# Splitting attention scores by 64 rows, and values in quarters ahead of the turns, in a hybrid decoder step

## The chip, the cores and the metric

The kernel runs on one core of a Trainium2 chip. The metric is the device time of one execution in microseconds. Engines are named as in the profile: PE is TensorE's matmul, PEld its weight load, DVE VectorE, ACT ScalarE, POOL GpSimd, SP SyncE.

## The reference

One step of a one-layer decoder: 1024 prompt tokens and 8 x 4 sample tokens, width 1024. After a modulated RMS norm come sparse attention in three branches (compressed, selected, window) with 8 query heads in 2 key/value groups of head size 64, a state-space branch, sigmoid gates, an MLP and a final norm. The change is in the prompt's attention. With 1024 tokens there are 16 blocks of 64 keys and 16 are selected, so the selected branch sees every earlier key.

```python
def attend_shared(q, k, v, dist, mask, table):
    s = jnp.einsum('ngrtd,nsgd->ngrts', q, k).astype(jnp.float32) + shared_bias(table, dist)
    p = masked_softmax(s, mask)
    return jnp.einsum('ngrts,nsgd->ngrtd', p.astype(v.dtype), v), p

# window branch: mask = (dist >= 0) & (dist <= WINDOW), WINDOW = 512
# selected branch: the same softmax over the keys of the chosen blocks
# compressed branch: keys and values are 32-token blocks, every 16 tokens, put through a small MLP
o = g_cmp * o_cmp + g_slc * o_slc + g_win * o_win
```

## The kernel before

The step is a chain of stages with a barrier of all engines behind each: inputs, norm, state space, projections, compression, `stage_prompt` (the prompt's attention), `stage_decode` (the samples'), and the tail with the large matmuls. The diff touches `stage_prompt` alone.

`stage_prompt` works through 8 blocks `qb` of 128 queries, and 17 units in each. Unit 0 is the compressed branch for all 8 heads. Then, for each pair `rp` of heads, come 4 units of the selected branch (`SLC`: keys 0 to the block's end, up to 1024) and 4 of the window branch (`WND`: up to 640 keys); a unit is one head of one group g. A unit passes through the engines like this:

- PE, `scores(u)`: 128 queries by n keys. Full fp32 accuracy comes from two products of a rounded type. `q_stack` holds on the group's own 64 rows the rounded queries, on the other 64 their remainders; `k_stack` holds the rounded keys on both halves, so the first product (line 1500) gives rounded times rounded plus remainder times rounded. The second (line 1503) multiplies the same `q_stack` by `k_lo`, which holds the keys' remainders on the group's 64 rows and zeros on the other 64. Over 512 keys each product is two matmuls.
- DVE adds the bias in PSUM (1703, 1705) and takes the row maxima (1708); ACT takes the exponential into `pr`, a ring of `NPR` buffers (1672); DVE takes reciprocals per pair of units (1727, 1728); POOL scales by them and the gate (1609).
- PE, `turn(v)`: transposes the 128*128 tiles of `pr` into one of two PSUM banks (1520), ACT copies them to `weights_slc` or `weights_win` (1645). `free_bank` waits for the copy of two uses ago.
- PE, `values(chunk)`: for a group of four units, products of the turned weights with the values (1542), two matmuls of 64 columns of the array for each tile of 128 keys.

All engines run programs written out in one order. PE's step s is `scores(s)`, then `turn(s - 4)`, then in some steps the late modulation (`ada_products`, line 86, in the step where unit 2, 6, 10 or 14 of a block is turned, and `ada_sums`, line 92, two steps later), which takes a transpose bank too, then the value chunks that are due. ACT's step is: the copies of s - 4, the modulation's copies, and then the exponential of s. POOL also prepares the next block's `q_stack`, `k_stack` and `k_lo` after units 4, 6 and 8. The score banks are two pairs (from block 4 on), freed by the exponentials.

Of the kernel before, what the change touches and what calls it, by code (L numbers as in the profile page):

```python
# [7 lines left out]
ALU = mybir.AluOpType  # L8
ACT = mybir.ActivationFunctionType
F32 = mybir.dt.float32  # L10
F32R = mybir.dt.float32r
# [4 lines left out]
P = 128  # L16
D = 1024
KD = D // P
T = 1024
# [5 lines left out]
HQ, G, R, HD = 8, 2, 4, 64  # L25
# [51 lines left out]
NC9 = 1 + NSEQ  # L77
# [12 lines left out]
def ada_sums(pe, out, partial, e):  # L90

    return pe.matmul(out, partial, e.condsum, start=True, stop=True)
# [1264 lines left out]
CMP, SLC, WND = range(3)  # L1357
# [15 lines left out]
def stage_prompt(nc, e):  # L1373
# [2 lines left out]

    U = list(prompt_units())
    NU, PER = len(U), 1 + 4 * R
    LAG, NPR = 4, 4
    SMALL = 512 // P  # L1380
    is_cmp = lambda u: u % PER == 0
    tiles = [HQ if is_cmp(u) else U[u][5] // P for u in range(NU)]
# [25 lines left out]
    chunks, finished = {}, {}  # L1408
    for qb in range(TB):
        chunks.setdefault(qb * PER + 1, []).append((qb, None, CMP, 0, 1))  # L1410
        for k in range(R):
            rp, br = k // 2, (SLC, WND)[k % 2]
            last = qb * PER + 4 * (k + 1)
            n = tiles[last]
            for x in range(2):
                chunks.setdefault(last + 2 + 2 * x, []).append((qb, rp, br, n * x // 2, n * (x + 1) // 2))
    for v in range(NU + 5):
        for qb, rp, br, t0, t1 in chunks.get(v, ()):
            if br == CMP or t1 == tiles[qb * PER + (4 * (2 * rp + br))]:
                finished[qb, rp, br] = len(finished) + 1  # L1420
    with ExitStack() as c:
        sb = lambda n, s, d=F32: c.enter_context(nc.sbuf_tensor(n, s, d))
# [8 lines left out]
        qx, kx = sb("q_swapped", [P, R, P]), sb("k_swapped", [P, 2, P])  # L1431
        qxh = sb("q_swapped_hi", [P, R, P], F32R)
        qst = sb("q_stack", [P, 2, R, G, P], F32R)
        klo = sb("k_lo", [P, 2, G, T], F32R)
        kst = sb("k_stack", [P, 2, G, T], F32R)
        q_loaded, k_loaded, q_hi, q_ready, k_hi, k_ready, k_cleared = (sem(n) for n in ("q_loaded", "k_loaded", "q_hi", "q_ready", "k_hi", "k_ready", "k_cleared"))
        (gates_turned, gates_kept, scores_done, dve_chain, maxima_done, exps_done, reciprocals_done, scaled, cmp_scaled, turned, turned_kept,
         values_done, outputs_kept) = (sem(n) for n in (
            "gates_turned", "gates_kept", "scores_done", "dve_chain", "maxima_done", "exps_done", "reciprocals_done", "scaled", "cmp_scaled", "turned",
            "turned_kept", "values_done", "outputs_kept"))  # L1440
        wada = sb("wada_late", [P, 2, KD, P])
        partial = sb("ada_partial", [P, P])
        ada_loaded = [sem(f"ada_loaded{i}") for i in range(2)]
        block = c.enter_context(nc.Block())
        bank, ps = e.bank, e.ps
# [28 lines left out]
        @block.tensor  # L1474
        def _(pe):
            for tb in range(TB):
                mm = pe.transpose(bank[7][:, tb * 24:(tb + 1) * 24], e.gates[:, tb * P:(tb + 1) * P], e.ident[0:24, 0:24])
            mm.then_inc(gates_turned, 1)
            for x in range(10):
                pe.matmul(bank[x % 4], e.ident, e.bt[:, 2 * (x % 4):2 * (x % 4) + 2, :].rearrange("p h c -> p (h c)"), start=True, stop=True)  # L1480
            pe.wait_ge(gates_kept, 1)

            def scores(u):
                qb, r, br, g, lo, n = U[u]
                if freed_by[u]:
                    pe.wait_ge(exps_done, freed_by[u])
                if br == CMP:
                    w = n // HQ
                    for i in range(HQ):
                        g, r = i % G, i // G  # L1490
                        h = slice(g * HD, (g + 1) * HD)
                        mm = pe.matmul(cmp_score(u)[:, g, r * w:(r + 1) * w], e.qT[h, r, qb * P:(qb + 1) * P], e.kcp[h, 0:w], start=True, stop=True)
                    mm.then_inc(scores_done, 1)
                    return
                if u % PER == 1:
                    pe.wait_ge(q_ready, 2 * (qb + 1))
                    pe.wait_ge(k_ready, 2 * (qb + 1))
                for a in range(0, n, 512):
                    m = min(512, n - a)
                    pe.matmul(score(u)[:, a:a + m], qst[:, qb % 2, r, g, :], kst[:, br - 1, g, lo + a:lo + a + m], start=True, stop=False)  # L1500
                for a in range(0, n, 512):
                    m = min(512, n - a)
                    mm = pe.matmul(score(u)[:, a:a + m], qst[:, qb % 2, r, g, :], klo[:, br - 1, g, lo + a:lo + a + m], start=False, stop=True)  # L1503
                mm.then_inc(scores_done, 1)

            def free_bank(x):
                if x >= 2:
                    pe.wait_ge(turned_kept, x - 1)
                return bank[4 + x % 2]

            def turn(u):
                n = U[u][5] // HQ if is_cmp(u) else P
                if is_cmp(u):
                    pe.wait_ge(cmp_scaled, u // PER + 1)
                else:
                    pe.wait_ge(scaled, scaled_after(u))
                for y in range(-(-tiles[u] // 4)):
                    b = free_bank(number["turn", u, y])
                    for t in range(4 * y, min(4 * y + 4, tiles[u])):
                        mm = pe.transpose(b[0:n, (t % 4) * P:(t % 4 + 1) * P], pr[:, u % NPR, t * n:(t + 1) * n], e.ident)  # L1520
                    mm.then_inc(turned, 1)

            def values(chunk):
                qb, rp, br, t0, t1 = chunk
                if t0 == t1:
                    return
                o = outp(qb)
                if br == CMP:
                    w = U[qb * PER][5] // HQ
                    pe.wait_ge(turned_kept, turned_after[qb * PER])  # L1530
                    if qb >= 2:
                        pe.wait_ge(outputs_kept, qb - 1)
                    for g in range(G):
                        mm = pe.matmul(o[g * HD:(g + 1) * HD, 0:R * P], e.vcp[0:w, 2 * g * HD:2 * g * HD + HD], ptc[0:w, g * R:(g + 1) * R, :], start=True, stop=False, skip_group_check=True)
                    mm.then_inc(values_done, 1)
                    return
                last = qb * PER + 4 * (2 * rp + br)
                lo, n = U[last][4] // P, tiles[last]
                pe.wait_ge(turned_kept, turned_after[last])
                for t in range(t0, t1):  # L1540
                    for g in range(G):
                        mm = pe.matmul(o[g * HD:(g + 1) * HD, 2 * rp * P:2 * (rp + 1) * P], (e.vslc, e.vwin)[br - 1][:, lo + t, 2 * g * HD:2 * g * HD + HD],
                                       pts[br - 1][:, g, :, t, :], start=False, stop=(br == WND and t == n - 1), skip_group_check=True)
                if t1 == n:
                    mm.then_inc(values_done, 1)

            for s in range(NU + LAG + 4):
                v = s - LAG
                if s < NU:
                    scores(s)  # L1550
                if v < 0:
                    continue
                if v < NU:
                    turn(v)
                if v in ada_at:
                    x = ada_at[v]
                    load_wait(pe, ada_loaded[x % 2], x // 2 + 1)
                    ada_products(pe, free_bank(number["ada", x])[:, 0:P], wada[:, x % 2], e.scT).then_inc(turned, 1)
                if v - 2 in ada_at:
                    x = ada_at[v - 2]  # L1560
                    b = free_bank(number["mod", x])
                    pe.wait_ge(turned_kept, number["ada", x] + 1)
                    ada_sums(pe, b[:, 0:NC9], partial[:, :], e).then_inc(turned, 1)
                for x in chunks.get(v, ()):
                    values(x)

        @block.gpsimd
        def _(pool):
# [21 lines left out]
            def keys(qb):  # L1590
# [7 lines left out]
                for g in range(G):  # L1598
                    if g or qb:
                        pool.wait_ge(k_ready, 2 * qb + g)  # L1600
                    pool.tensor_tensor(klo[lanes[g], :, g, q], e.kT[lanes[g], :, q], kst[lanes[g], :, g, q], ALU.subtract).then_inc(k_ready, 1)
                pool.wait_ge(k_ready, 2 * (qb + 1))

            def scale(u):
# [3 lines left out]
                h, k, p = HQ * br + g * R + r, sum_at(u), pr[:, u % NPR, 0:n]  # L1608
                pool.tensor_scalar(p, p, rinv[:, k:k + 1], gT[:, qb, h:h + 1], ALU.mult, ALU.mult).then_inc(scaled, 1)  # L1609

            for g in range(G):
                if g:
                    pool.wait_ge(k_cleared, g)
                pool.memset(klo[lanes[1 - g], :, g, :].bitcast(F32), 0.0).then_inc(k_cleared, 1)
            pool.wait_ge(k_cleared, G)
            queries_hi(0)
            queries_lo(0)
            keys(0)
# [9 lines left out]
        def _(act):  # L1628
# [18 lines left out]
            for s in range(NU + LAG + 5):  # L1647
# [3 lines left out]
                if v in ada_at:  # L1651
                    g = number["ada", ada_at[v]]
                    act.wait_ge(turned, g + 1)
                    act.activation(partial[:, :], bank[4 + g % 2][:, 0:P], ACT.Copy).then_inc(turned_kept, 1)
                if v - 2 in ada_at:
                    f = ADA_EARLY + ada_at[v - 2]
                    g = number["mod", ada_at[v - 2]]
# [1207 lines left out]
```

## Time and profile before

| what | value |
|---|---|
| median of 3 runs | 2447.4 us (2446.97 to 2451.7) |
| the profiled execution's own time | 2447.4 us |
| its span | 2445.6 us |
| granted TensorE clock, mean | 0.927 |
| PE busy, share of the span | 88% |
| DVE, ACT, POOL busy | 37%, 29%, 21% |

In the answers, a line such as `L1520 PE MATMUL ps<-consts,pr 128*128 128x128 f32 x8` reads: line 1520, on PE, writes PSUM from the identity and `pr`, uses 128 rows * 128 columns of the array, moves 128x128 elements, 8 times. A number in brackets is the engine's idle time just before, with what ended it. In a timeline the first two numbers are the start and the duration in us; a matmul's end is modelled, so the distance between two starts tells more than a duration.

### The profile page before, as it was taken

Reading aid. Unit: us, or ns where it says so; the run is one execution under the profiler, and the core shown is the slowest. Engines: PE = TensorE matmul, PEld = TensorE weight load, DVE = VectorE, ACT = ScalarE, POOL = GpSimd, SP = SyncE. Lnnn points to the kernel's source line nnn. Section 1 sums busy time; section 2 is a strip of 40 time slices with the busy share of each in tenths; the row PEclk is TensorE's granted clock in tenths of the full one; section 3 lists DMA queues with packets and bytes.
Section 4 is the critical chain, followed back from the end, with each engine's and each line's share of the span. In section 5 each row is a group of like instructions: output and inputs, shape, how many; then the busy total and the mean of one; then the engine's idle time right before and its main releaser. Section 6 shows DMA issues by size and latency. Waiting matters only on the chain. (4 is left out here: it accounts for less than half of the span.)

```text
span 2445.6 us, 32920 instructions
## 1 busy us (share of the span) xinstructions
PE 2157.7 (88%) x13512; PEld 1812.2 (74%) x13512; DVE 895.2 (37%) x1752; ACT 715.2 (29%) x1485; POOL 514.3 (21%) x506
## 2 busy tenths in 40 slices
PE   7694969978998898884659999999999999999998
PEld 4453645546554566652449999999999999999997
DVE  2597001105442665642453111345412422422424
ACT  3320300003222576652233222333312311311313
POOL 0250000011112654421112211211121122211120
PEclk8886679989998899996879999999999999999999
DMA  8102042325431321106643111311111111111112
GB/s 319 16 1 75 37 114 38 113 73 185 172 138 39 91 74 52 50 26 228 254 182 97 44 51 45 115 35 44 44 48 48 44 44 44 45 51 44 44 54 78
DMA packets 212870, 201.48 MB, mean 82 GB/s; under 512 B 37327, under 2 KB 194999, under 8 KB 204065
## 3 DMA queue, kind: packets, MB, share of 16 engines
q1 hardware_dynamic: 200926, 131.40, 18.3%
q0 software_dynamic: 9216, 67.11, 7.3%
q8 instruction: 107, 1.75, 0.3%
q10 hardware_dynamic: 2578, 0.88, 0.1%
q14 instruction: 43, 0.34, 0.1%
HBM read 177.62 MB, written 21.58 MB: 81 GB/s over the span
## 5 line engine op out<-in xcount | busy, mean ns | idle before, releaser
L2116 PE MATMUL ps<-tail,tail 128*128 128x356 f32 (+2 forms) x2304 | 756.7, 328 | 9.5 <-POOL tail L2514 9.5
L2118 PE MATMUL ps<-tail,tail 128*128 128x356 f32 (+2 forms) x2304 | 750.7, 326 | 0.0
L2117 PE MATMUL ps<-tail,tail 128*128 128x356 f32 (+2 forms) x2304 | 748.9, 325 | 0.0
L2116 PEld LDWEIGHTS ps<-tail,tail 128*128 128x128 f32 x2304 | 435.5, 189 | 12.1 <-POOL tail L2514 9.7
L2117 PEld LDWEIGHTS ps<-tail,tail 128*128 128x128 f32 x2304 | 435.7, 189 | 2.5
L2118 PEld LDWEIGHTS ps<-tail,tail 128*128 128x128 f32 x2304 | 435.8, 189 | 0.0
L2514 POOL TENSOR_TENSOR tail<-tail,tail 128x1024 fp32r<-128x1024 f32 x96 | 232.4, 2421 | 936.9 <-ACT tail L2361 936.9
L2545 DVE SCALAR_TENSOR_TENSOR tail<-ps,mod,tail 128x346 f32<-128x346 f32 (+2 forms) x120 | 68.7, 573 | 344.3 <-PE ps L2118 334.9
L2361 ACT ACTIVATE tail<-tail 128x1024 fp32r<-128x1024 f32 x96 | 101.0, 1053 | 320.2 <-PE ps L2118 314.3
L1609 POOL TENSOR_SCALAR pr<-pr,row_reciprocals,gT 128x640 f32<-128x640 f32 (+7 forms) x128 | 98.7, 781 | 151.4 <-DVE row_reciprocals L1728 150.5
L1256 PE MATMUL ps<-xT,w1T 128*128 128x512 f32 (+1 forms) x288 | 121.7, 579 | 0.0
L2416 ACT ACTIVATE tail<-tail,tail 128x346 f32<-128x346 f32 (+2 forms) x96 | 56.0, 583 | 195.5 <-DVE tail L2585 100.2
L2579 DVE TENSOR_TENSOR tail<-ps,tail 128x346 f32<-128x346 f32 (+2 forms) x96 | 50.4, 525 | 154.0 <-PE ps L2118 95.1
L2528 DVE TENSOR_TENSOR tail<-tail,tail 128x346 f32<-128x346 f32 (+2 forms) x48 | 28.9, 601 | 209.4 <-ACT tail L2381 209.4
L1108 PE MATMUL ps<-wk,hT 128*128 128x384 f32 (+1 forms) x288 | 98.6, 506 | 7.5 <-DMA wk<-in_w_in 7.5
L1520 PE MATMUL ps<-consts,pr 128*128 128x128 f32 (+7 forms) x592 | 92.2, 282 | 13.8 <-POOL pr L1609 9.6
L1256 PEld LDWEIGHTS ps<-xT,w1T 128*128 128x128 f32 x288 | 53.3, 200 | 58.4 <-issue 57.7
L1672 ACT ACTIVATE pr<-ps,nmax 128x640 f32<-128x640 f32 (+7 forms) x128 | 89.5, 699 | 18.0 <-DVE nmax L1708 16.1
L1708 DVE TENSOR_REDUCE nmax<-ps 128x1 f32<-128x640 f32 (+7 forms) x128 | 90.6, 708 | 4.4
L1108 PEld LDWEIGHTS ps<-wk,hT 128*128 128x128 f32 (+1 forms) x288 | 54.2, 190 | 51.2 <-issue 11.2
L1520 PEld LDWEIGHTS ps<-consts,pr 128*128 128x128 f32 (+7 forms) x592 | 66.9, 139 | 28.7 <-POOL pr L1609 13.7
L1703 DVE TENSOR_TENSOR ps<-ps,bt 128x256 f32<-128x256 f32 (+1 forms) x128 | 52.4, 409 | 92.7 <-PE ps L1503 92.2
(441 smaller groups left out, 2711.6 us busy)
## 6 DMA issues: line engine op xcount, KB each, us to landing
tail<-in_w_ff SPq DMA_DIRECT2D x64, 512.0 KB, 3.8
wada_late<-in_w_ada SPq DMA_DIRECT2D x32, 512.0 KB, 4.2
wada<-in_w_ada SPq DMA_DIRECT2D x4, 2048.0 KB, 11.9
tail<-in_w_in SPq DMA_DIRECT2D x16, 512.0 KB, 3.7
x_keep<-xT SPq DMA_DIRECT2D x1, 4224.0 KB, 11.5
h_keep<-hT SPq DMA_DIRECT2D x1, 4224.0 KB, 13.4
tail<-x_keep SPq DMA_DIRECT2D x1, 4224.0 KB
xrow<-in_x_prompt SPq DMA_DIRECT2D x8, 512.0 KB, 7.2
```

Source lines behind the costliest of these rows:

```text
L1108: mm = pe.matmul(bank[4 + h][0:rows(tb), 0:3 * KVW], e.hT[:, k, tb * P:tb * P + rows(tb)], wk[:, k, h * 3 * KVW:(h + 1) * 3 * KVW], start= ...
L1256: mm = pe.matmul(bank[4 + i % 2][:, 0:G * C], e.w1T[:, kv, sp, :, :].rearrange("p j e -> p (j e)"), xT2[:, i % 2, sp, 0:G * C], start=(sp ...
L1520: mm = pe.transpose(b[0:n, (t % 4) * P:(t % 4 + 1) * P], pr[:, u % NPR, t * n:(t + 1) * n], e.ident)
L1609: pool.tensor_scalar(p, p, rinv[:, k:k + 1], gT[:, qb, h:h + 1], ALU.mult, ALU.mult).then_inc(scaled, 1)
L1672: act.activation(p, score(s), ACT.Exp, bias=nmax[:, s % 4:s % 4 + 1], accum_out=rsum[:, sum_at(s):sum_at(s) + 1]).then_inc(exps_done, 1)
L1708: dve.tensor_reduce(nmax[:, u % 4:u % 4 + 1], s, AXX, ALU.max, negate=True).then_inc(maxima_done, 1)
L2116: pe.matmul(out, whi[:, kw, :], xlo(kx), start=(i == 0), stop=False)
L2117: pe.matmul(out, wlo[:, kw, :], xhi(kx), start=False, stop=False)
L2118: mm = pe.matmul(out, whi[:, kw, :], xhi(kx), start=False, stop=(i == n - 1))
L2361: act.activation(whi[:, x % 2], wraw[:, x % 2], ACT.Copy).then_inc(w_hi, 1)
L2514: pool.tensor_tensor(wlo[:, x % 2], wraw[:, x % 2], whi[:, x % 2], ALU.subtract).then_inc(w_split, 1)
L2545: ins = dve.scalar_tensor_tensor(out=xT[:, f, a:a + m], in0=b[:, 0:m], scalar=gx[:, 0:1], in1=xT[:, f, a:a + m], op0=ALU.mult, op1=ALU.add)
```

## The change

- `k_lo` loses its dimension of groups: both groups' remainders lie in one tensor, each on its own 64 rows, and the second score product takes 64 rows of `q_stack` and of `k_lo`. The clearing of the zero halves on POOL and its semaphore go.
- `pr` has five buffers in place of four.
- The values of a group of four units are issued in four chunks, one to four steps behind the group's last turn, in place of two chunks at two and four steps. A chunk that begins at the group's first tile stays behind the step's turn, as does the compressed branch's; every other is issued between the step's scores and its turn.
- `ada_partial` has two buffers in place of one.

```diff
-    LAG, NPR = 4, 4
+    LAG, NPR = 4, 5
...
-            for x in range(2):
-                chunks.setdefault(last + 2 + 2 * x, []).append((qb, rp, br, n * x // 2, n * (x + 1) // 2))
+            for x in range(4):
+                chunks.setdefault(last + 1 + x, []).append((qb, rp, br, n * x // 4, n * (x + 1) // 4))
...
-            if br == CMP or t1 == tiles[qb * PER + (4 * (2 * rp + br))]:
+            if br == CMP or t1 == tiles[qb * PER + (4 * (2 * rp + br))] and t1 > t0:
...
-        klo = sb("k_lo", [P, 2, G, T], F32R)
+        klo = sb("k_lo", [P, 2, T], F32R)
...
-        partial = sb("ada_partial", [P, P])
+        partial = sb("ada_partial", [P, 2, P])
...
+                h = slice(g * HD, (g + 1) * HD)
...
-                    mm = pe.matmul(score(u)[:, a:a + m], qst[:, qb % 2, r, g, :], klo[:, br - 1, g, lo + a:lo + a + m], start=False, stop=True)
+                    mm = pe.matmul(score(u)[:, a:a + m], qst[h, qb % 2, r, g, :], klo[h, br - 1, lo + a:lo + a + m], start=False, stop=True)
...
+                late = [x for x in chunks.get(v, ()) if x[2] == CMP or x[3] == 0]
+                for x in chunks.get(v, ()):
+                    if x not in late:
+                        values(x)
                 if v < NU:
                     turn(v)
...
-                    ada_sums(pe, b[:, 0:NC9], partial[:, :], e).then_inc(turned, 1)
-                for x in chunks.get(v, ()):
+                    ada_sums(pe, b[:, 0:NC9], partial[:, x % 2, :], e).then_inc(turned, 1)
+                for x in late:
                     values(x)
...
-                    pool.tensor_tensor(klo[lanes[g], :, g, q], e.kT[lanes[g], :, q], kst[lanes[g], :, g, q], ALU.subtract).then_inc(k_ready, 1)
+                    pool.tensor_tensor(klo[lanes[g], :, q], e.kT[lanes[g], :, q], kst[lanes[g], :, g, q], ALU.subtract).then_inc(k_ready, 1)
...
-            for g in range(G):
-                if g:
-                    pool.wait_ge(k_cleared, g)
-                pool.memset(klo[lanes[1 - g], :, g, :].bitcast(F32), 0.0).then_inc(k_cleared, 1)
-            pool.wait_ge(k_cleared, G)
```

## Rows read from the trace of the kernel before

**Rows 1.** The page: span, and busy time of each engine.

```profile
span 2445.6 us, 32920 instructions
PE 2157.7 (88%) x13512; PEld 1812.2 (74%) x13512; DVE 895.2 (37%) x1752; ACT 715.2 (29%) x1485; POOL 514.3 (21%) x506
```

**Rows 2.** Busy time by stretch, the prompt's attention (columns as in its first line).

```profile
core 0: us, PE busy (x) PEld busy (x) DVE busy (x) ACT busy (x) POOL busy (x), PEclk, DMA share, GB/s
780.50:1098.25 317.75, 273.78 (x2226) 191.55 (x2225) 188.27 (x481) 198.73 (x543) 150.49 (x205) 0.95 0.22 59
```

**Rows 3.** Waits of PE, 780.5 to 893.13 us: total, times, longest.

```profile
PE ps L1520 <- POOL pr L1609: 9.6, 8, 2.3
PE ps L1520 <- ACT weights_win L1645: 1.5, 3, 0.8
PE ps L1520 <- DVE pr L1721: 0.9, 1, 0.9
PE ps L86 <- ACT weights_win L1645: 0.7, 2, 0.4
PE ps L1500 <- ACT pr L1670: 0.6, 1, 0.6
```

**Rows 4.** Waits of PE, 893.13 to 1098.3 us.

```profile
PE ps L92 <- ACT weights_win L1645: 9.4, 8, 1.6
PE ps L86 <- ACT weights_win L1645: 6.7, 8, 1.2
PE ps L86 <- ACT weights_slc L1645: 6.3, 8, 1.3
PE ps L92 <- ACT weights_slc L1645: 5.6, 8, 1.2
PE ps L1520 <- ACT weights_win L1645: 1.3, 2, 0.7
PE ps L1500 <- ACT pr L1672: 0.6, 2, 0.3
```

**Rows 5.** Timeline of PE in block 7: turns, values and scores.

```profile
1055.41 1.04 PE L1520 MATMUL ps<-consts,pr 128*128 128x128 f32 x8
...
1056.38 1.52 PE L1542 MATMUL ps<-weights_win,vwin 128*64 128x256 f32 x12
...
1057.83 0.57 PE L1500 MATMUL ps<-k_stack,q_stack 128*128 128x512 f32 x2
...
1058.23 0.51 PE L1503 MATMUL ps<-k_lo,q_stack 128*128 128x512 f32 x2
...
1065.44 1.95 PE L1542 MATMUL ps<-weights_slc,vslc 128*64 128x256 f32 x16
...
1067.32 0.73 PE L1500 MATMUL ps<-k_stack,q_stack 128*128 128x512 f32 x2
...
1068.36 0.71 PE L1520 MATMUL ps<-consts,pr 128*128 128x128 f32 x5
...
1068.82 0.71 PE L1500 MATMUL ps<-k_stack,q_stack 128*128 128x512 f32 x2
...
1074.97 1.04 PE L1520 MATMUL ps<-consts,pr 128*128 128x128 f32 x8
...
1075.77 0.53 PE L1500 MATMUL ps<-k_stack,q_stack 128*128 128x512 f32 x2
...
1076.14 0.52 PE L1503 MATMUL ps<-k_lo,q_stack 128*128 128x512 f32 x2
```

**Rows 6.** Groups by line, the weight loads: busy us, mean ns, idle before.

```profile
L1503 PEld LDWEIGHTS ps<-k_lo,q_stack 128*128 128x128 f32 x192 | 34.8, 201 | 3.1
...
L1492 PEld LDWEIGHTS ps<-kcp,qT 64*128 64x128 f32 x128 | 8.6, 205 | 3.8 <-ACT pr L1672 2.7 <-issue 1.1
```

**Rows 7.** Timeline of PE in the state-space stage, at half clock.

```profile
158.64 0.47 PE L563 MATMUL ps<-consts,U 128*128 128x128 f32 x1
159.05 0.27 PE L564 MATMUL ps<-consts,small 8*128 8x8 f32 x1
159.25 0.47 PE L563 MATMUL ps<-consts,U 128*128 128x128 f32 x1
```

**Rows 8.** Timeline of PE, same stage and clock: 64 rows added onto 128.

```profile
254.18 1.22 PE L633 MATMUL ps<-big,UT 128*128 128x128 f32 x4
255.33 0.80 PE L636 MATMUL ps<-Fre,Sre 64*128 64x128 f32 x4
255.92 0.64 PE L636 MATMUL ps<-Fim,Sim 64*128 64x128 f32 x4
256.49 1.01 PE L633 MATMUL ps<-big,UT 128*128 128x128 f32 x3
```

**Rows 9.** Timeline of PE: waits for a copy with ACT free.

```profile
1054.09 0.65 PE L86 MATMUL ps<-wada_late,scT 128*32 128x128 f32 x16 [0.34 <-ACT weights_slc L1645]
...
1059.86 0.39 PE L92 MATMUL ps<-consts,ada_partial 128*128 128x9 f32 x2 [0.25 <-ACT weights_slc L1645]
...
1088.58 0.65 PE L86 MATMUL ps<-wada_late,scT 128*32 128x128 f32 x16 [0.67 <-ACT weights_win L1645]
...
1093.78 0.39 PE L92 MATMUL ps<-consts,ada_partial 128*128 128x9 f32 x2 [0.58 <-ACT weights_win L1645]
```

**Rows 10.** Timeline of ACT and PE in block 7: an exponential, then the wait.

```profile
1063.03 1.11 ACT L1672 ACTIVATE pr<-ps,nmax 128x1024 f32<-128x1024 f32 x1 [0.53 <-DVE nmax L1708]
...
1064.87 0.64 PE L86 MATMUL ps<-wada_late,scT 128*32 128x128 f32 x16 [1.24 <-ACT weights_win L1645]
```

**Rows 11.** Waits of ACT, 780.5 to 1098.3 us.

```profile
ACT weights_slc L1645 <- PE ps L1520: 39.6, 34, 3.1
ACT weights_win L1645 <- PE ps L1520: 31.3, 25, 2.6
ACT pr L1672 <- DVE nmax L1708: 16.1, 36, 1.5
```

**Rows 12.** Timeline of POOL at the stage's start.

```profile
768.44 3.65 POOL L1614 MEMSET k_lo<- 64x2048 f32 x2 [56.42 <-POOLq L66]
...
772.33 0.61 POOL L1576 CAST q_swapped_hi<-q_swapped 128x512 fp32r<-128x512 f32 x1 [0.23 <-DMA q_swapped<-qT]
```

**Rows 13.** Busy time by stretch, the start of the stage and its clock.

```profile
780.00:785.00 5.00, 3.54 (x29) 2.70 (x28) 3.87 (x18) 1.65 (x8) 0.40 (x1) 0.78 0.33 79
...
782.75:810.06 27.31, 24.36 (x151) 16.80 (x152) 14.43 (x58) 12.82 (x57) 14.39 (x27) 0.50 0.24 66
```

More of the change, by code:

```diff
@@ L1433, in stage_prompt @@
         qst = sb("q_stack", [P, 2, R, G, P], F32R)
-        klo = sb("k_lo", [P, 2, G, T], F32R)
+        klo = sb("k_lo", [P, 2, T], F32R)
         kst = sb("k_stack", [P, 2, G, T], F32R)
-        q_loaded, k_loaded, q_hi, q_ready, k_hi, k_ready, k_cleared = (sem(n) for n in ("q_loaded", "k_loaded", "q_hi", "q_ready", "k_hi", "k_ready", "k_cleared"))
+        q_loaded, k_loaded, q_hi, q_ready, k_hi, k_ready = (sem(n) for n in ("q_loaded", "k_loaded", "q_hi", "q_ready", "k_hi", "k_ready"))
         (gates_turned, gates_kept, scores_done, dve_chain, maxima_done, exps_done, reciprocals_done, scaled, cmp_scaled, turned, turned_kept,
@@ L1653, in _ @@
                     act.wait_ge(turned, g + 1)
-                    act.activation(partial[:, :], bank[4 + g % 2][:, 0:P], ACT.Copy).then_inc(turned_kept, 1)
+                    act.activation(partial[:, ada_at[v] % 2, :], bank[4 + g % 2][:, 0:P], ACT.Copy).then_inc(turned_kept, 1)
                 if v - 2 in ada_at:
```

## The prediction

> **What bounds the kernel now.** I read the page first. TensorE is busy 88% of the span, the others under 40% [rows 1], but one core's stages follow each other with a barrier between, so what matters is the one stage that the diff touches. The table of busy time by stretch gives it: from the first score matmul (780.5 us) to the last value matmul's end (1098.25) is 317.75 us, TensorE busy 273.8, ACT 198.7, DVE 188.3, POOL 150.5 [rows 2]. TensorE bounds the stage; it stands idle 44 us. Whatever is added to TensorE's own stream comes out at the end unless it falls into those 44 us, and whatever shortens them is gained, at most.
>
> Then the waits of TensorE, in two stretches. To 893 us (query blocks 0 to 3) it waits 9.6 us for POOL's scaling (8 waits, longest 2.3) and little else [rows 3]. From 893 us on (blocks 4 to 7) it waits 13.0 us ahead of the late modulation's products (L86) and 15.0 us ahead of their sums (L92), always for an ACT copy out of one of the two transpose banks [rows 4]. These 32 waits, 28.0 us, are what a new order of values and turns can act on.
>
> Next, the stream itself at full clock, block 7: T is a turn (L1520), V the value products (L1542), S the score products with k_stack (L1500) and K those with k_lo (L1503). I looked for what a change of the array's shape costs, since S, K and T use 128*128, V 128*64, L86 128*32 and L1492 64*128. T(8) to S to K without a change: 1074.97 to 1076.14, 1.17 us. T(8), V(12), S, K: 1055.41 to 1058.23, 2.82 us, so the excursion costs 1.65 us [rows 5]. V's own stream is 0.1075 us a matmul: V(16) takes 1.88 us to the next start, V(12) 1.45, four more for 0.43 [rows 5]. 12 x 0.1075 = 1.29. The rest, 0.36 us, buys two changes of shape: 0.18 us each. That is the unit price of this prediction.
>
> A weight load with fewer rows is no cheaper and the price is not one of columns alone. L1492 (64 rows) loads in 205 ns, L1503 (128 rows) in 201 [rows 6]. Further up, 128-row transposes alternate with 8-row ones at half clock: 0.40 us after the large, 0.20 after the small [rows 7]. T's stream there is twice the full clock's 0.11 us (T(8) to S is 0.80, T(5) to S 0.46 [rows 5]), so 0.40 holds 0.18 beside it, and an 8-column matmul has hardly a stream to fill 0.20. Changes of row count cost as much as changes of column count. The nearest row to what the diff makes is in that stage too: 4 matmuls of 128 rows, then 8 of 64 rows that add onto the same banks (4 pairs, the two of a pair side by side), each group 1.15 us to the next start, where four times 0.22 is 0.88 [rows 8]. A way in and a way out thus cost 0.27, 0.14 us a change.
>
> **The change part by part.**
>
> *k_lo by 64 rows.* K had 128 rows, half zeros; now the lhs and rhs are sliced to one head group's 64 rows, a 64*128 shape between a 128*128 S and a 128*128 T or a 128*64 V. K is neither shorter (same columns, same count x192) nor paired with another matmul on the other 64 rows: all K of a unit lie on one half, and the next unit's K is behind an S of 128 rows. So it brings nothing on TensorE and adds shape changes. The Trainium skill (TensorEngine Tiling, Key Properties) says that changing the tiling mode drains TensorE while changing the tile within one mode does not. The excursions of [rows 5, 8] agree with it, with stop and exposed load together at 0.14 to 0.18 us; if it didn't hold for a row slice inside one accumulation, the sum below would lose its K part.
>
> *Values in quarters, three of them ahead of the turn.* Before, halves at 2 and 4 units after the last; now quarters at 1 to 4 units after it, the first behind the turn, the others between K and T.
>
> Both together are a count of shape changes per four units. Before: T-L86, L86-V, V-S, L92-V, V-S, five. After, with four or more tiles: first unit S-K, K-T, T-V, V-S; second S-K, K-V, V-T, T-L86, L86-S; third S-K, K-V, V-T; fourth the same three. Fifteen, ten more. Blocks 3 to 7 have 4 such groups each: 200 more. Block 0 (one tile, one non-empty quarter, behind the turn as before) has 8 more a group, block 1 has 7, block 2 has 8: 4 x 23 = 92. In all 292 x 0.18 = 52.6 us more for TensorE. The quarters alone, with K still of 128 rows, would make T-V, V-S; K-V, V-T, T-L86, L86-S; K-V, V-T; K-V, V-T: ten against five, so 100 more in blocks 3 to 7, or 18 us. The row slice's share is the other 34.6.
>
> *What the new order gives back.* A turn needs a copy before L86 or L92 can take a bank. In the stage's last microseconds there are no more scores, ACT is idle when the turn ends, and L86 still waits 0.67 us, L92 0.58, behind a window turn; behind a turn of the selected branch two in block 7 are 0.34 and 0.25 [rows 9]. With 8 waits of each kind the floor is 8 x (0.67 + 0.58 + 0.34 + 0.25) = 14.7 us of the 28.0. So 13.3 us can be gained: it is the time for which ACT was still in an exponential, as at 1064.87 (a wait of 1.24 us, an exponential of 1.11 just ahead of the copies) [rows 10]. Evened-out value work does move T away from the exponential; I take 10. The POOL waits, 9.6 us in the first four blocks, shrink because V now sits ahead of T and because TensorE comes later anyway; I take 5. Of the remaining 5.7 us of small waits (1.5, 0.9, 0.7, 0.6, 1.3, 0.6 us) [rows 3, 4] I take 3. Bounds: 0, and 28.6 with every such wait gone (13.3 + 9.6 + 5.7).
>
> *Five buffers of pr.* The exponential of unit s waits for the turn of s-4 (now s-5). But ACT's program puts the copies of s-4, which wait for that same turn, ahead of it. The list of ACT's waits shows the copies waiting for L1520 for 70.9 us in total, and the exponential waiting for DVE 16.1 [rows 11], not for a turn. Nothing. If that order were gone the wait would be one of the copies' (1.2 us mean over 59).
>
> *Second ada_partial.* Its reader L92 runs two units later, its next writer four. Nothing.
>
> *No clearing of k_lo.* Two memsets, 3.65 us on POOL from 768.44, but the next POOL instruction then waits 0.23 us more for the DMA of q_swapped [rows 12]. That transfer hides them: nothing. Were it earlier, 3.65 us would be gained, as POOL's chain from there on releases the first S at 780.5.
>
> **Sum.** Against the profiled execution, 2447.4 us with a span of 2445.6, which is also the median: +52.6 - 10 - 5 - 3 = +34.6. Predicted 2482 us. The loss must be in this stage alone: 318 becomes some 352; what comes later is shifted, not changed.
>
> **Bounds.** The price: 0.18 is from the full clock and these very lines; 0.14 [rows 8] would give 41 and 2470; half of it (a stop of the array with the load hidden behind a long K) gives 26; in the stretch at half clock, 782.75 to 810.06 [rows 13], it is about 0.2. Nothing absorbed at all gives 2447.4 + 53 = 2500; half the price with the 18 us given back gives 2456.
>
> **Rivals.**
>
> *The row slice is free, and the order pays (faster).* For it: the rows with 64-row matmuls on 128-row ones [rows 8] are of the slow clock and not of the rounded type. Against: they do stop. Then only the quarters' 18 us stand against the waits given back: 2447 with the 18 of my terms, 2447.4 + 18 - 28.6 = 2437 with all of them. It decides for faster once S-K costs nothing and the waits give back over 23 us. Chance 0.17, of it 0.12 faster and 0.05 within 0.2%.
>
> *Half price.* A change costs 0.09 us (an estimate, half the price of [rows 5]), as the next load hides behind a long K: 26.3 - 18 = +8, 2456; if still more of it falls into TensorE's 44 idle us, down to 2449. Against: 28 of the 44 stand behind the turn, where the floor holds. Chance 0.18, of it 0.05 within 0.2%.
>
> *The clock.* 27.3 us at the stage's start ran at 1.2 GHz, after TensorE had been busy 3.54 of 5 us [rows 13]. If its halts at the changes of shape kept it there through block 1, to 832.74, some 20 us of its work at half rate would cost 10 to 20 us more, 2492 to 2502. Against: with more to do, it idles less in the waits. Chance 0.07.
>
> *The forecast:* 0.58; its own range 2462 to 2502.
>
> **Range and chances.** 2441 to 2502 leaves out about half of the faster cases (0.06) and the ends of the others (some 0.1). Within 0.2% (4.9 us) is what a measurement of this kernel can't tell from no change. Faster 0.12, same 0.05 + 0.05 = 0.10, slower 0.78.
>
> **What would show it.** In the profile after: TensorE's busy time and span of the stage up together (about 352 us); S to K start at full clock at about 0.47 us behind a turn, for two S matmuls of 512 and 128 columns, where it is 0.37 now [rows 5], as the K load starts only after S has drained; K to T longer by 0.1 to 0.2; the L86 and L92 waits of blocks 4 to 7 at 15 to 20 us; POOL's at under 6; the first S still at about 780.5; the exponential still without a wait for a turn. Wrong it would be if S to K kept its 0.37 us, or if the waits behind the turn vanished below their floor.

## The result, and the profile after

The changed kernel takes 2486.92 us, median of 4 runs (2473.67 to 2536.17), the kernel before 2447.18 beside it (2437.66 to 2451.7). The ratio is 1.0153, with a 95% interval of 1.0109 to 1.0197 (the run at 2536.17 is left out of the ratio as a slow one; its mean granted clock was 0.896, that of the others 0.917 to 0.922). Forecast were 2482 us, 2441 to 2502, and slower. The profiled execution took 2484.93 us, its span is 2483.1.

The page, first its span and the engines' busy time [rows 1]:

```profile
span 2483.1 us, 32916 instructions
PE 2220.2 (89%) x13512; PEld 1819.0 (73%) x13512; DVE 897.2 (36%) x1752; ACT 719.1 (29%) x1485; POOL 511.2 (21%) x504
```

It has the same number of matmuls, and 62.5 us more of busy TensorE for 37.5 us more of span. Busy time by stretch of the changed kernel: the whole stage as in [rows 2], its blocks 4 to 7, and its blocks 0 to 3.

```profile
782.85:1137.45 354.60, 333.56 (x2226) 196.33 (x2224) 190.78 (x481) 202.33 (x543) 150.88 (x205) 0.89 0.19 53
921.30:1137.45 216.15, 198.64 (x1459) 119.79 (x1458) 117.62 (x258) 130.69 (x314) 84.48 (x100) 1.00 0.15 43
...
781.87:921.30 139.43, 135.90 (x783) 77.50 (x782) 73.16 (x223) 71.63 (x230) 66.40 (x106) 0.72 0.25 69
```

The stage is 36.9 us longer (354.6 for 317.75), so the loss is there. It begins 2.35 us later, at 782.85, and what comes behind it is 1.7 us shorter. To see where in the stage the loss lies, here are blocks 4 to 7 of the kernel before:

```profile
893.13:1098.25 205.12, 174.92 (x1460) 126.19 (x1458) 114.94 (x259) 129.25 (x314) 84.88 (x100) 1.00 0.17 45
```

Blocks 4 to 7, at full clock in both, took 205.1 us and take 216.2: +11.0, with TensorE's busy time up by 23.7. Blocks 0 to 3 took 113.6 us (779.53 to 893.13) and take 139.4: +25.8. The larger part of the loss is where the smaller part of the work is, and there the granted clock (the column behind POOL's) is 0.72. The stretch at 1.2 GHz, 27.3 us before [rows 13], is now this one:

```profile
786.30:864.80 78.50, 77.09 (x365) 44.68 (x362) 35.41 (x122) 35.00 (x129) 31.87 (x57) 0.50 0.23 64
```

In it TensorE shows as busy 77.1 of 78.5 us, against 24.4 of 27.3 before, and yet the clock stays down. The late start has to do with the clock too. Ahead of its first scores TensorE works through 20 products for the bias (L1480), the kernel before first:

```profile
769.06 10.55 PE L1480 MATMUL ps<-bt,consts 128*128 128x512 f32 x20
```

```profile
770.14 11.80 PE L1480 MATMUL ps<-bt,consts 128*128 128x512 f32 x20
```

The granted clock rises to full at 772.5 us there before and at 776.1 now.

TensorE's waits in blocks 4 to 7 of the changed kernel [rows 4]:

```profile
PE ps L86 <- ACT weights_win L1645: 5.4, 8, 0.7
PE ps L92 <- ACT weights_win L1645: 4.6, 8, 0.6
PE ps L86 <- ACT weights_slc L1645: 4.0, 8, 0.7
PE ps L92 <- ACT weights_slc L1645: 3.3, 8, 0.6
```

28.0 us became 17.3. For POOL's scaling, in blocks 0 to 3, it waits less than the 9.6 us of [rows 3]:

```profile
PE ps L1521 <- POOL pr L1614: 2.9, 3, 1.4
```

Next comes the timeline of TensorE in block 7 [rows 5], with the second product now on 64 rows (L1501 is S, L1504 K, L1521 T, L1543 V), then the weight loads of the same moment:

```profile
1097.05 0.54 PE L1501 MATMUL ps<-k_stack,q_stack 128*128 128x512 f32 x2
1097.52 0.55 PE L1504 MATMUL ps<-k_lo,q_stack 64*128 64x512 f32 x2
1098.00 1.09 PE L1521 MATMUL ps<-consts,pr 128*128 128x128 f32 x8
```

```profile
1097.51 0.29 PEld L1504 LDWEIGHTS ps<-k_lo,q_stack 64*128 64x128 f32 x2 [0.19 <-issue]
1098.00 0.86 PEld L1521 LDWEIGHTS ps<-consts,pr 128*128 128x128 f32 x8 [0.19 <-issue]
```

In the kernel before, the turn behind the last K of [rows 5], and the weight loads of a K and a turn in block 7, are:

```profile
1076.49 1.04 PE L1520 MATMUL ps<-consts,pr 128*128 128x128 f32 x8
```

```profile
1058.17 0.30 PEld L1503 LDWEIGHTS ps<-k_lo,q_stack 128*128 128x128 f32 x2
1058.52 0.86 PEld L1520 LDWEIGHTS ps<-consts,pr 128*128 128x128 f32 x8
```

S to K is 0.47 us where it was 0.37, K to T 0.48 where it was 0.35 (1076.14 to 1076.49). Before each of the two the weight load now stands idle for 0.19 us, where before it followed the load ahead of it without such a gap, and it starts only with its matmul. The Trainium skill (TensorEngine Tiling (Array Packing), Key Properties) says that a change of tiling mode drains TensorE; by that rule, the trace agrees, and the bill is 0.10 and 0.13 us.

### The profile page after: what moved, and what is told of

Same layout as the page of the kernel before. It is cut to its first block and busy times, and to the rows that moved or that the text cites. A ratio compares the mean times of both kernels' runs of the same rounds, so it can differ in the third digit from the quotient of the medians.

```text
span 2483.1 us, 32916 instructions
## 1 busy us (share of the span) xinstructions
PE 2220.2 (89%) x13512; PEld 1819.0 (73%) x13512; DVE 897.2 (36%) x1752; ACT 719.1 (29%) x1485; POOL 511.2 (21%) x504
## 5 line engine op out<-in xcount | busy, mean ns | idle before, releaser
L1521 PE MATMUL ps<-consts,pr 128*128 128x128 f32 (+7 forms) x592 | 102.8, 302 | 3.6 <-POOL pr L1614 2.9
L1521 PEld LDWEIGHTS ps<-consts,pr 128*128 128x128 f32 (+7 forms) x592 | 65.3, 143 | 45.0 <-issue 30.9
## 6 DMA issues: line engine op xcount, KB each, us to landing
x_keep<-xT SPq DMA_DIRECT2D x1, 4224.0 KB, 11.5
```

## The experiments

Each was compared with the kernel before on the same chip, and ratios are to it. The first L1492 of this stage stands between 768 and 783 us in the profiles below, a difference that arises in stages ahead, which no edit touches. So what an edit does is read from the lengths of blocks, and not from the profiled executions' whole times.

**k64: the row slice alone.** The order, the ring and the clearing are those before.

```diff
+                    h = slice(g * HD, (g + 1) * HD) if True else slice(0, P)
-                    mm = pe.matmul(score(u)[:, a:a + m], qst[:, qb % 2, r, g, :], klo[:, br - 1, g, lo + a:lo + a + m], start=False, stop=True)
+                    mm = pe.matmul(score(u)[:, a:a + m], qst[h, qb % 2, r, g, :], klo[h, br - 1, g, lo + a:lo + a + m], start=False, stop=True)
```

> The kernel before with one edit: the second score product takes 64 rows of q_stack and k_lo; order, ring and clearing as before. Theory 'each change of shape has a price': 8 more changes per four units, 256 in all; in blocks 4 to 7 of the changed kernel TensorE's busy time rose by 23.6 us for 160 more changes, 0.15 us each, so +38 us of TensorE work, some 8 of it inside waits that shrink: +30 us, more if the half-clock stretch at the stage's start grows. S to K start about 0.47 us in block 7. Rival 'the row slice is free, and the order is what cost': within 0.2% of before, S to K start 0.37 us.

Measured: 2495.14 us, ratio 1.0203 (1.0164 to 1.0242). The slice alone costs about as much as the whole change (1.0153, 1.0109 to 1.0197; the intervals overlap). Its stage is 359.4 us long (318.7 before, from the first L1492 to the last V), +40.7, with 95.6 us at half clock. S to K behind values is 0.49 us in block 7, where it was 0.40, so the slice is not free.

**order: the new order alone.** The edit is that of the change to the chunks, `late` and the values ahead of the turn; the second product is on 128 rows, with four buffers.

```diff
-            for x in range(2):
-                chunks.setdefault(last + 2 + 2 * x, []).append((qb, rp, br, n * x // 2, n * (x + 1) // 2))
+            for x in range(4):
+                chunks.setdefault(last + 1 + x, []).append((qb, rp, br, n * x // 4, n * (x + 1) // 4))
...
+                late = [x for x in chunks.get(v, ()) if x[2] == CMP or x[3] == 0]
+                for x in chunks.get(v, ()):
+                    if x not in late:
+                        values(x)
...
-                for x in chunks.get(v, ()):
+                for x in late:
                     values(x)
```

> The kernel before with the changed kernel's order alone: values in quarters, three of them ahead of the turn; second product on 128 rows, four buffers. Price theory: 108 more changes of shape at 0.15 are +16 us of TensorE work, against 10.7 us less of L86 and L92 waits (as in the changed kernel) and 5 to 7 less of POOL's: between -3 and +3 us, if the half-clock stretch stays at 27 us. Rival 'the order is what cost': most of the 37 us here. Rival 'the order pays': -10 us or more.

Measured: 2447.73 us against 2451.53, ratio 0.9982 (0.9957 to 1.0006). The order costs nothing and gains nothing that can be told from no change. Its waits in blocks 4 to 7:

```profile
PE ps L86 <- ACT weights_win L1649: 5.4, 8, 0.7
PE ps L92 <- ACT weights_win L1649: 4.6, 8, 0.6
PE ps L86 <- ACT weights_slc L1649: 4.0, 8, 0.7
PE ps L92 <- ACT weights_slc L1649: 3.9, 8, 0.6
```

They are 17.9 us, 10.1 less than before, and TensorE's busy time in these blocks is 186.46 us for 174.92, 11.5 more. So both halves of the forecast's zero are real here: the changes of shape cost what the waits give back. The waits for POOL did not shrink: 10.3 us in its blocks 0 to 3, where the expectation had 5 to 7 less than 9.6.

**k64_late and k64_early: the slice in half of the blocks.** The slice of k64, `if qb >= 4` or `if qb < 4`.

> The kernel before with the second product on 64 rows in query blocks 4 to 7 alone (64 of the 128 units). Price theory: blocks 0 to 3 and their clock as before; 128 more changes at 0.15 in blocks 4 to 7, +19 us of work there, 2 to 6 of it inside waits: +13 to +17 us. Clock theory, in which most of the loss is the longer half-clock stretch of blocks 0 to 2 and a change at full clock costs little: under +8 us.

> The kernel before with the second product on 64 rows in query blocks 0 to 3 alone. If it is these changes of shape that hold the clock at 1.2 GHz: the half-clock stretch reaches from 783 us beyond 833 us (27 us of it before) and the four blocks, 113.6 us before, take 130 us or more, +15 us or more for the kernel. If the clock is let up as before at about 810 us: 64 units with two changes each at 0.12 to 0.15, less what falls into POOL's waits, +8 to +14 us.

Measured: late 2459.88 us, ratio 1.0049 (1.0027 to 1.0070); early 2481.18 us, ratio 1.0145 (1.0105 to 1.0185). By stretch: blocks 4 to 7 of late, then blocks 0 to 3 of early with its half-clock part.

```profile
882.10:1097.40 215.30, 192.27 (x1458) 123.10 (x1458) 114.92 (x258) 129.92 (x313) 84.95 (x100) 1.00 0.16 43
```

```profile
770.30:914.20 143.90, 142.31 (x783) 81.80 (x782) 72.94 (x223) 73.08 (x232) 67.25 (x108) 0.67 0.25 67
773.40:869.00 95.60, 94.26 (x437) 53.36 (x437) 41.91 (x141) 41.23 (x146) 40.78 (x69) 0.50 0.22 61
```

Late: 215.3 for 205.1 us, +10.2, and 17.4 us more busy TensorE for 128 changes of shape, 0.136 us each; its waits shrink by 6.3 us to 21.7, which makes up for most of the difference. Its blocks 0 to 3 are as before (113.8 us). Early: 143.9 for 113.6, +30.3, with 95.6 us at half clock. Together these are 40.5 us, about the 40.7 of k64: the two parts add, and the same 64 units cost three times as much where the clock goes with them. Late, 8.4 us by its median, fell short of the 13 to 17 us that the price theory gave it; early, 29.7 us, was twice what it gave without the clock.

**tail64 and tail128: is it the halt or the rows that hold the clock?** In blocks 0 to 3 the second product is cut before its last 16 keys; the small part is on 64 rows in tail64 and on 128 in the control.

```diff
+                parts = [(a, min(512, n - a), slice(0, P)) for a in range(0, n, 512)]
+                if qb < 4:
+                    parts = [(0, n - 16, slice(0, P)), (n - 16, 16, slice(g * HD, (g + 1) * HD))]
+                for a, m, h in parts:
...
```

> The kernel before, in query blocks 0 to 3 with the second product of each unit cut in two: all keys but the last 16 on 128 rows, the last 16 on 64 rows. Two changes of shape a unit, as with the whole product on 64 rows, but nearly all columns stream on 128 rows. If the changes of shape (the halts) hold the clock at 1.2 GHz: a half-clock stretch well beyond 30 us again and blocks 0 to 3 at 135 us or more. If it is the columns streamed on only 64 rows that count: the stretch ends after 27 to 35 us, the blocks take 113.6 us plus the price of changes and of one more matmul, 122 to 130 us.

> The control for the run with the last 16 keys on 64 rows: the same cut, but both parts on 128 rows, so one more matmul and weight load a unit and no change of shape. 64 more weight loads of 0.11 us (full clock) to 0.2 (half) in blocks 0 to 3: 113.6 us become 118 to 124, the half-clock stretch stays at about 27 us. The difference of the two runs is the price of two changes of shape a unit and what they do to the clock.

Measured, one execution each, so without a ratio: tail64 2474.3 us, tail128 2453.57 (the kernel before on that chip: 2430.22 to 2455.23 in 17 runs). Blocks 0 to 3 and the half-clock stretch, tail64 first:

```profile
779.40:917.90 138.50, 136.50 (x849) 89.03 (x848) 72.90 (x223) 73.00 (x232) 66.91 (x108) 0.72 0.26 69
782.60:861.10 78.50, 77.94 (x395) 51.74 (x395) 35.05 (x122) 33.65 (x125) 31.76 (x56) 0.50 0.25 67
```

```profile
782.30:897.40 115.10, 102.52 (x849) 74.19 (x848) 73.94 (x223) 70.00 (x231) 65.72 (x106) 0.87 0.31 83
786.80:814.10 27.30, 25.02 (x162) 18.75 (x160) 13.54 (x56) 12.98 (x57) 14.37 (x27) 0.50 0.21 61
```

The two have the same matmuls and the same columns, but for 16 columns a unit on 64 rows, and differ by 23.4 us. The stretch is 78.5 us against 27.3, though the first stretch is the more fully busy of the two by the profile. So a longer low clock goes with the changes of shape, or with the halts that they bring, and not with many columns streamed through half the rows. Which of the first two it is, no run here separates. The control's blocks, 115.1 us, are shorter than the 118 to 124 expected.

**after_ring4 and ring4_again: the changed kernel with four buffers.** `LAG, NPR = 4, 4`. Between them, **after_again** is the changed kernel once more.

> The changed kernel with four buffers of pr in place of five. Theory: the fifth buffer does nothing, as ACT's copies of the same unit stand ahead of the exponential: the same block lengths to 0.3 us and the same time as the changed kernel, about 1.5% above before. Rival: the ring lets the exponentials run ahead, then blocks 4 to 7 get longer by 0.5 us or more each.

> The changed kernel with four buffers of pr once more. Its first profile had blocks 0, 1 and 4 to 7 as the changed kernel's to 0.2 us, and differed only in blocks 2 and 3, by the half-clock stretch (119.5 us for 78.5). If the clock falls by chance, both kernels' runs overlap on the same chip; if the fifth buffer does something that the clock answers to, this one stays 20 us or more above.

> The changed kernel once more, beside the same with four buffers of pr: 2474 to 2487 us in most runs as at first; the length of the half-clock stretch (78 us in the first profile) sets which.

Measured: ring of four 2522.1 us (2498.12 to 2535.21) and 2519.88 (2489.03 to 2533.33); the changed kernel again 2495.35 (2488.79 to 2505.74), ratio 1.0225 (1.0170 to 1.0279). In the profiles, blocks 4 to 7 of after_ring4 last 46.0, 50.6, 52.9 and 66.7 us, those of after_again the same four numbers, and blocks 0 and 1 26.9 and 39.9 against 26.8 and 39.9. The fifth buffer does no work of its own. What differs is how long the half clock lasts: 78.5 us in both profiles of the changed kernel, and with four buffers, in the profile of after_ring4 (2498.12 us), this:

```profile
782.40:901.90 119.50, 118.15 (x551) 67.06 (x550) 51.39 (x166) 50.27 (x173) 48.24 (x81) 0.50 0.21 57
```

and in the profile of ring4_again (2531.63 us) this:

```profile
781.60:979.60 198.00, 196.73 (x856) 108.06 (x856) 79.17 (x235) 79.81 (x247) 69.48 (x110) 0.50 0.19 52
```

Six of eight runs with four buffers took 2508 us or more, one of ten with five. That is not enough to say that the ring matters to the clock. On the first chip the ratio with four buffers is 1.0324 (1.0273 to 1.0375); on the second, with the two runs above 2530 us left out, it is 1.0224 (1.0145 to 1.0302), and that of the changed kernel beside it 1.0225. The expectation of the same time holds on the second chip and was missed on the first. What is shown is what the clock can cost: block 2, with the same matmuls in the same order, takes 37.4 us in the changed kernel, part of it at full clock, and 50.6 us in both profiles with four buffers, all of it at half. Whether the ring has a part in that, and if so why, stays open.

**after_burst: can the clock be lifted?** Six more matmuls at the end of block 0 of the changed kernel.

```diff
+                if v == PER - 1:
+                    for x in range(6):
+                        pe.matmul(bank[7], e.ident, e.bt[:, 0:2, :].rearrange("p h c -> p (h c)"), start=True, stop=True)
```

> The changed kernel with six matmuls of 128x512 between the identity and the bias table, into a bank that is free then, in the step that turns the last unit of query block 0 (12 rows of 0.43 us at full clock, 5 to 10 us in all); their result is not used. Clock theory: an unbroken stream lets the clock up there, and it stays up as it did in blocks 3 to 7 despite the changes of shape: the half-clock stretch of 78 us becomes some 30 to 35, blocks 1 and 2 take 33 to 35 us each in place of 39.9 and 37.4, and the kernel is 2 to 10 us faster than the changed one for all the added work. Rival, in which the changes themselves keep it down wherever they are: the stretch stays near 78 us or starts anew, and the kernel is 5 to 10 us slower than the changed one.

Measured: 2497.64 us (2470.72 to 2501.35) beside after_again's 2495.35. By stretch, cut where the clock changes:

```profile
784.90:819.00 34.10, 32.84 (x158) 19.83 (x158) 16.26 (x65) 13.94 (x59) 15.45 (x29) 0.50 0.30 81
819.00:839.60 20.60, 18.18 (x113) 9.94 (x112) 10.37 (x30) 10.53 (x37) 11.34 (x19) 1.00 0.18 51
839.60:863.50 23.90, 23.90 (x113) 13.98 (x115) 10.29 (x30) 9.75 (x32) 4.95 (x9) 0.50 0.23 61
863.50:880.50 17.00, 15.55 (x117) 8.48 (x119) 10.20 (x29) 10.62 (x33) 13.79 (x21) 1.00 0.22 63
880.50:914.60 34.10, 34.10 (x155) 17.32 (x143) 12.46 (x33) 11.86 (x33) 7.55 (x12) 0.50 0.17 43
```

The burst ran from 815.33 and the clock came up at 819.0, but it fell again at 839.6 and at 880.5: 92.1 us at half clock in all, where after_again has 78.5. My expectation that it stays up once lifted was wrong: blocks 1 to 3 lose it twice more, after stretches of 20.6 and 17.0 us at full clock. The rival had that right, but not its 5 to 10 us: the ratio, 1.0184 (1.0107 to 1.0260), can't be told from after_again's 1.0225, and one of the four runs, at 2470.72 us, is the shortest of any run of a kernel with the whole change. The stretches are those of one execution.

**halves_ahead: halves, ahead of the turn.** The chunks of before, issued between the scores and the turn; six changes a group for five.

```diff
+                late = [x for x in chunks.get(v, ()) if x[2] == CMP]
+                for x in chunks.get(v, ()):
+                    if x not in late:
+                        values(x)
                 if v < NU:
                     turn(v)
...
-                for x in chunks.get(v, ()):
+                for x in late:
                     values(x)
```

> The kernel before with its value chunks left as halves, two and four units behind the group's last turn, but issued between the step's scores and its turn instead of behind the turn. One more change of shape a group (4 for T-L86-V-S), 32 in all, +5 us of TensorE work at 0.15; the second product on 128 rows. If it is the place ahead of the turn that gives ACT its time, L86 and L92 waits fall from 28 us towards 18 and the kernel gets faster than before by 3 to 7 us. If it is the even spread in quarters, the waits stay above 24 us and the kernel is 0 to 5 us slower.

Measured: 2441.86 us against 2449.67, ratio 0.9963 (0.9938 to 0.9989), faster. Its 32 waits add up to 17.9 us, as in order. Its blocks 4 to 7 take 197.3 us, 7.8 less than before and 7.3 less than in order. The place ahead of the turn shortens the waits; by this pair the quarters add only changes of shape.

**values_between: values between the turn and the late modulation.** The halves of before, with one block of code moved.

```diff
                     turn(v)
+                for x in chunks.get(v, ()):
+                    values(x)
                 if v in ada_at:
...
-                for x in chunks.get(v, ()):
-                    values(x)
```

> The kernel before with its halves of values issued behind the turn, as before, but ahead of the late modulation's matmuls instead of behind them: T, V, L86 and T, V, L92. The count of changes of shape stays: T-V, V-L86, L86-S and T-V, V-L92. The value products (0.9 us and more in blocks 4 to 7) stand in the time of the copy that L86 and L92 wait for. Price theory with the floor: the floor was the copy itself, so nearly all 28 us of waits in blocks 4 to 7 go, less what comes back as ACT is held by L86 ahead of its exponential: 15 to 27 us faster than before. Rival: the wait moves to the exponential and comes back as a wait for POOL or for a score bank: within 5 us of before.

Measured: 2424.6 us against 2450.36, ratio 0.9905 (0.9874 to 0.9935). Its waits from the same view, whole stage:

```profile
PE ps L1520 <- POOL pr L1609: 8.2, 6, 1.8
PE ps L1520 <- ACT weights_win L1645: 3.0, 4, 1.0
PE ps L86 <- ACT weights_slc L1645: 2.3, 5, 0.7
...
PE ps L92 <- ACT weights_slc L1645: 1.7, 4, 0.6
```

and its timeline in block 6, V and L86 without a wait:

```profile
1010.59 1.08 PE L1542 MATMUL ps<-weights_win,vwin 128*64 128x256 f32 x8
1011.61 0.64 PE L86 MATMUL ps<-wada_late,scT 128*32 128x128 f32 x16
```

The 28.0 us of waits are 4.0, and none came back: blocks 4 to 7 take 180.1 us, 24.9 less than before. The floor that I had set under these waits was a floor of the order T, L86, not of the data: a copy of 512 columns takes 0.59 us in either kernel, but the value products can be issued in that time. This beats the kernel before by 26 us and, by the two ratios (0.9905 and 1.0153), the changed one by some 60.

One row speaks against a simple account of the clock. This kernel keeps the count of changes of shape by design, and its half-clock stretch is still longer than before, where it was 27.3 us, and 3.4 more at 827 us:

```profile
780.80:825.20 44.40, 41.33 (x239) 26.69 (x239) 23.74 (x85) 21.52 (x86) 23.22 (x41) 0.50 0.27 74
```

Its blocks 0 to 3 take 116.0 us, 2.4 more than before. So the number of changes of shape is not all that the length of this stretch depends on.

## Why the prediction came out

The sum was +34.6 us against the profile, which showed +37.5. The direction and the main mechanism, a price for each change of shape, came out; that the number came so near is luck, as the price was too large and the clock, put at nothing, made up for it. Point by point:

- *TensorE bounds the stage.* Shown: 36.9 of the 37.5 us are there, and work added to TensorE's stream came out at the end less what shrinking waits took up (k64_late: 17.4 us of work, 10.2 of time; order: 11.5 us of work in blocks 4 to 7, none of time).
- *Each change of shape has a price.* Shown: S to K 0.47 us as forecast, and k64 is slower by itself. The size was too large: 0.136 us (k64_late) to 0.148 (23.7 us for 160 changes in blocks 4 to 7 of the changed kernel), not 0.18. The 0.36 us of [rows 5] was for an excursion with V between T and S; [rows 8] had 0.14. At 0.148 the 292 changes are 43 us, not 52.6, so this term was too large by over 9 us.
- *The row slice brings nothing and is the larger share, the quarters' part is paid back by the waits.* Shown by k64 (1.0203) and order (0.9982); in the slice's share a part is the clock's.
- *The waits behind the turn go from 28 to their floor, by 10 us.* 10.7 us. What they stand at, 17.3, is in the forecast's 15 to 20. That this is a floor was wrong: values_between.
- *POOL's waits shrink by 5, small ones by 3.* In blocks 0 to 3 of the changed kernel TensorE waits 2.9 us for POOL, so 6.7 less, and the small waits went nearly all. Of the two reasons given, V ahead of T is not one: order and halves_ahead have it and wait 10.3 and 10.9 us for POOL. TensorE's later coming is: k64, with V behind T, waits 1.1.
- *Five buffers, second partial, no clearing: nothing.* The ring: no block at full clock changed. Without the memset the first POOL cast still waits for the DMA of q_swapped and starts at 772.96 us, 3.82 behind that transfer's issue (769.14); before it was 3.90 (768.43 to 772.33). That an earlier transfer would have gained 3.65 us was wrong: TensorE itself is in L1480 and L1492 until the first S, which starts at 780.54 before and at 782.86 now, 2.3 us later than the sign given for it. The second `ada_partial` was not tried by itself.
- *The clock.* This is the step that failed. It stood among the rivals at 0.07, with 10 to 20 us on top of the forecast, while the forecast itself kept the stretch at 27.3 us. It came: 78.5 us in the profile. In blocks 4 to 7, at full clock in both kernels, the forecast's terms gave 160 x 0.18 - 10, less a little, 17 or 18 us, and +11.0 were measured. In blocks 0 to 3 they gave 132 x 0.18 = 24 less the waits, some 16 or 17, and +25.8 were measured. There TensorE's busy time rose by 36.1 us (99.8 to 135.9). At 0.148 the 132 changes are 19.5 of these; the other 16.6 are the clock's, an estimate, as the price at half clock was not measured by itself. The pair tail64 and tail128 gives as much: 34.0 us more busy time for 128 changes, of which 17.4 at 0.136, and 16.6 are left. With the price and the waits as measured (43.2 us less 22.3), but the clock as before, the sum would have come to some 21 us, 2468 in all.

## What to carry to other kernels

Count the changes of array shape in TensorE's order as one counts instructions, some 0.14 us each here at full clock, and don't slice a lone matmul to its 64 useful rows: with the same columns to stream, the half-empty 128-row matmul was cheaper than two changes. Whether a slice pays where several matmuls share it was not tried here. Where TensorE waits for a copy, look for independent products to issue in that time: moving the values ahead of the late modulation, nine lines up, gave 26 us. And where a stage begins at half clock, price a change to TensorE's order also for the case that this stretch grows: here it grew from 27 to 78 us with the change, and to 44 with an order that adds no change of shape.

## What the hardware showed that I had not expected

TensorE can show as busy for 77.9 of 78.5 us and stay at 1.2 GHz (tail64), while the control with the same columns comes up after 27.3 us with 25.0 busy; that the busy time of the profile, whose ends are modelled, counts the halts is my reading of it, and no run here shows it directly. After a burst of plain matmuls (after_burst) the clock came up, 3.7 us from the burst's start, and stayed up for 20.6 us. The length of the stretch varied, with the same matmuls in the same order, from 78.5 us (profiled executions of 2484.93 and 2488.79 us) over 119.5 (2498.12) to 198 (2531.63); the last two are with four buffers. Thus the changed kernel is not only slower but less steady, 2473.67 to 2536.17 us; the kernel before stayed within 2430 to 2456 us over all its runs.
